# Counting above a found threshold: from kept counts of the search instead of a further count

## The chip, the cores and the metric

One Trainium2 chip, all 8 cores, one launch. Every core runs the same program on its own share of the tokens and needs nothing from the others. A core has TensorE (PE, matmuls into PSUM), VectorE (DVE), ScalarE (ACT), GpSimd (POOL), SyncE (SP, issues the DMAs), SBUF with 128 partitions and PSUM with eight banks. The time is device microseconds of the slowest core.

## The reference

One layer over 2048 tokens of width 1024: a sparse attention and a pooling branch side by side, an output projection, then a gated FFN with a convolution over three tokens, with RMS norms between. The change touches the choice of keys: every query takes the 256 keys of the highest index score.

```python
rel = jax.nn.relu(jnp.einsum("bqid,bsd->bqis", qi, k_idx).astype(jnp.float32))
score = jnp.einsum("bqi,bqis->bqs", wi.astype(jnp.float32), rel)
score = jnp.where(admissible[None], score, -jnp.inf)
vals, idx = lax.top_k(score, n_top)            # n_top = 256
valid = jnp.isfinite(vals)
c_sel = jax.vmap(lambda cb, ib: cb[ib])(c, idx)
logits = ... * scale - slopes * |qpos - idx|   # only over the chosen keys
p = jax.nn.softmax(jnp.where(valid, logits, -jnp.inf))
```

`top_k` breaks ties by the lower index, so the kernel needs for every query the value of the 256th score, and how many scores are above it.

## The kernel before

Each core owns two tiles of 128 queries, tile 0 early (1024 keys reach all that it may see) and tile 1 late (2048 keys), and a small set of rows for the two tokens ahead of each tile, which the convolution needs (the halo: 128 rows of 512 keys, four rows to a query). Their scores are `scA`, `scB` and `scH`, queries on the partitions. The stages follow one another: keys and latents of all tokens, index scores, the search for the threshold, the masks and the value stage (`value_steps`), output projection, FFN.

The search finds the 256th value bit by bit, on the 32 bits of the float cut into two halves: first 15 rounds over the upper halves (`his`), then 16 rounds over the lower ones (`los`), of those keys whose upper half is the one found. A round in `search` tests one threshold per query. For tile 0 ScalarE counts alone: `sign_sum` adds up the signs of 1024 keys less the threshold (`early_signs`), and VectorE derives the next `early_bias`. For tile 1 and the halo VectorE writes masks of 0 and 1 (`make_masks`, three instructions, the second and third beside PE's work), PE folds them to 128 columns each by matmuls with an identity (`fold_counts`, 16 and 4 matmuls into bank 6), and VectorE reduces the bank to a count (`late_counts`, into `cnt`). If the count is at least `least`, the bit stays. One more count stands before the first search (the negative scores, line 1567).

Behind each search the kernel wants to know how many keys are strictly larger than the value found. `larger` gets it as one more round: a bias shifted by one, three masks with `is_gt`, a sign sum, a fold and a reduce; `to_counts` puts the result in `taken`, and `leave` or line 1603 take it off `need`. That makes `ROUNDS = 34`: 1 + 15 + 1 + 16 + 1.

PE and ScalarE do other work between the rounds, the side work: the projections for pooling and queries, 88 steps of PE in all. `side_steps(n)` says how many steps are issued before fold n (13 (n+1) // 5 before), a written order, not a scheduler. ScalarE takes one piece of it per round at most, each after the round's sign sum (`side_work`). The last eight pieces are the query heads: ScalarE writes `qlH` and a copy `stage`, GpSimd subtracts to get `qlL` (line 523). Four heads stand behind the last sign sum. PE starts the value stage's logits when all heads are done.

After the second search VectorE counts the halo's ties (line 1600), PE adds them up over the four rows of a query (`before_summed`), and VectorE makes the selection of tile 0 (called mask A here: lines 1628, 1615, 1618, 1621, 1625), then starts on the logits and on mask B of tile 1, which begins with line 1640. All VectorE operations that depend on each other are joined by `link`, a semaphore that the next one waits for.

## Time and profile before

| | us |
|---|---|
| median of 3 runs | 625.37 (623.59 to 633.10) |
| the profiled execution, its own time | 627.37 |
| its span, slowest core (7) | 625.6 |
| spans of the eight cores | 616.7 to 625.6 |
| PE busy, share of the span | 546.8, 87% |
| VectorE busy | 468.7, 75% |
| ScalarE busy | 328.8, 53% |
| GpSimd busy | 102.7, 16% |

The page describes one execution on its slowest core. Busy shares are means over stages with different limits: in the FFN PE has nearly no idle time, in the search PE, VectorE and ScalarE take turns. The time itself is some 2 us more than the span. PEclk is the clock that TensorE was granted, 1.0 being full speed (2.4 GHz), 0.5 half of it (1.2 GHz).

### The profile page before, as it was taken

What the parts mean: (1) busy time and instruction counts of PE and PEld (TensorE: products, weight loads), DVE (VectorE), ACT (ScalarE), POOL (GpSimd) and SP (SyncE); (2) the same over time, 40 slices, a digit from 0 to 9 for tenths busy, and PEclk for the clock granted to TensorE, in tenths of its full rate; (3) what the DMA queues carried; (4) which work ended last, traced back from release to release, by engine and by line L of the source; (5) the groups of instructions that cost most, each with busy time, mean ns of one, the idle gap of its engine ahead of it and who ended that gap; (6) DMA issues with size and microseconds to landing.
All of it is one profiled execution on the core that took longest, in us unless ns stands there. A gap on an engine that the chain in (4) does not pass through costs nothing.

```text
span 625.6 us, 10082 instructions; the slowest of 8 cores (616.7 to 625.6 us)
## 1 busy us (share of the span) xinstructions
PE 546.8 (87%) x3757; PEld 479.2 (77%) x3757; DVE 468.7 (75%) x1045; ACT 328.8 (53%) x592; POOL 102.7 (16%) x69
## 2 busy tenths in 40 slices
PE   3898998788849763699899997999999999999994
PEld 3898885466637642587678887899999999999993
DVE  3599689978997898898867755647776777677684
ACT  2465447864424557355446544636455555555444
POOL 1000000003410123003000002622123332233300
PEclk9998999979998996899999989899999999999898
DMA  7971030021101400001100000453456555565301
GB/s 239 288 268 68 1 135 0 5 65 39 65 35 68 167 4 1 0 1 39 64 1 1 2 2 34 106 206 128 149 198 190 187 176 171 187 202 160 110 2 68
DMA packets 18337, 59.87 MB, mean 96 GB/s; under 512 B 2800, under 2 KB 3696, under 8 KB 18160
## 3 DMA queue, kind: packets, MB, share of 16 engines
q1 hardware_dynamic: 18288, 59.22, 28.9%
q8 instruction: 30, 0.49, 0.3%
q14 instruction: 19, 0.16, 0.1%
HBM read 58.17 MB, written 1.05 MB: 95 GB/s over the span
## 4 chain that ended last, share of the span: by engine, by line
PE 63%; DVE 26%; ACT 4%; issue 3%; DMA 2%; SPq 1%; DVEq 0%; ACTq 0%
PE ps L558 10%; PE ps L559 9%; PE ps L560 9%; DVE junk L1497 4%; PE ps L731 4%; PE ps L939 3%; PE ps L940 3%; PE ps L941 3%; PE ps L824 3%; PE ps L841 2%; PE ps L842 2%; DMA xq<-in_xq 2%; PE ps L648 2%; DVE cnt L1508 2%; PE ps L590 2%
## 5 line engine op out<-in xcount | busy, mean ns | idle before, releaser
L590 PE MATMUL ps<-wckR,xraw 128*128 128x192 f32 x256 | 50.5, 358 | 15.8 <-DVE wckR L1338 10.6
L731 PEld LDWEIGHTS ps<-junk,identB 128*128 128x128 bf16 x544 | 32.8, 102 | 40.1 <-DVE junk L1497 39.3
L731 PE MATMUL ps<-junk,identB 128*128 128x128 bf16 x544 | 39.6, 228 | 25.3 <-DVE junk L1497 25.0
L841 PE MATMUL ps<-pt,cL 128*128 128x256 f32 x192 | 52.6, 307 | 7.9 <-DVE pt L1734 7.9
L590 PEld LDWEIGHTS ps<-wckR,xraw 128*128 128x128 f32 x256 | 46.6, 210 | 16.1 <-issue 13.9
L1191 ACT ACTIVATE pt<-ps 128x512 fp32r<-128x512 f32 x48 | 28.8, 600 | 49.0 <-PE ps L824 49.0
L842 PE MATMUL ps<-pt,cH 128*128 128x256 f32 x192 | 48.4, 285 | 0.0
L509 POOL TENSOR_TENSOR wL<-wraw,wH 128x1024 fp32r<-128x1024 f32 x13 | 31.3, 2421 | 95.7 <-DVE scB L1625 47.2
L1734 DVE TENSOR_TENSOR pt<-ps,pt 128x512 fp32r<-128x512 f32 x48 | 33.1, 689 | 18.2 <-ACT pt L1191 17.9
L841 PEld LDWEIGHTS ps<-pt,cL 128*128 128x128 f32 x192 | 37.4, 195 | 9.4 <-DVE pt L1734 8.6
L984 ACT ACTIVATE wH<-wraw 128x1024 fp32r<-128x1024 f32 x33 | 34.7, 1057 | 17.9 <-PE ps L560 17.9
L558 PE MATMUL ps<-h2H,wL 128*128 128x260 f32 x152 | 43.4, 286 | 0.0
L560 PE MATMUL ps<-h2H,wH 128*128 128x260 f32 x152 | 43.1, 284 | 0.0
L559 PE MATMUL ps<-h2L,wH 128*128 128x260 f32 x152 | 43.1, 284 | 0.0
L509 POOL TENSOR_TENSOR wT<-rawK,wT 128x1024 fp32r<-128x1024 f32 x8 | 19.9, 2492 | 126.7 <-ACT wT L984 93.6
L1184 ACT ACTIVATE prob<-prob,nb 128x512 f32<-128x512 f32 x48 | 34.5, 718 | 10.0 <-DVE nb L1729 10.0
L1821 DVE SCALAR_TENSOR_TENSOR acc<-ps,cw,acc 128x256 f32<-128x256 f32 x44 | 21.3, 483 | 23.0 <-ACT acc L1252 23.0
L842 PEld LDWEIGHTS ps<-pt,cH 128*128 128x128 f32 x192 | 37.5, 195 | 0.0
L1115 ACT ACTIVATE junk<-lo,early_bias 128x1024 bf16<-128x1024 uint16 x17 | 19.6, 1151 | 29.7 <-DVE early_bias L1533 19.6
L824 PE MATMUL ps<-ident,prob 128*128 128x128 f32 x192 | 31.6, 290 | 3.0 <-ACT prob L1184 3.0
L824 PEld LDWEIGHTS ps<-ident,prob 128*128 128x128 f32 x192 | 22.6, 147 | 14.1 <-ACT prob L1184 11.8
L984 ACT ACTIVATE wT<-rawK 128x1024 fp32r<-128x1024 f32 x21 | 22.2, 1059 | 17.9 <-PE ps L560 17.6
(375 smaller groups left out, 1722.9 us busy)
## 6 DMA issues: line engine op xcount, KB each, us to landing
rawK<-in_w_up SPq DMA_DIRECT2D x25, 512.0 KB, 4.2
wraw<-in_w_up SPq DMA_DIRECT2D x19, 512.0 KB, 4.3
xraw<-in_x_keys SPq DMA_DIRECT2D x16, 512.0 KB, 8.8
wraw<-in_w_in SPq DMA_DIRECT2D x12, 512.0 KB, 3.3
rawK<-in_w_down SPq DMA_DIRECT2D x12, 512.0 KB, 4.1
wraw<-in_w_down SPq DMA_DIRECT2D x10, 512.0 KB, 4.1
wraw<-in_w_o SPq DMA_DIRECT2D x4, 512.0 KB, 3.5
rawK<-in_w_o SPq DMA_DIRECT2D x4, 512.0 KB, 7.8
```

The source lines that it names most:

```text
L509: G_.tensor_tensor(part_lo(u), raw(u), f(part_hi(u)), ALU.subtract).then_inc(w_lo_pool, 1)
L558: T.matmul(out, aL, bH, start=start, stop=False)
L559: T.matmul(out, aH, bL, start=False, stop=False)
L560: return T.matmul(out, aH, bH, start=False, stop=stop)
L590: ins = T.matmul(key_bank(t), key_tokens(t)[:, k], wckR[:, k], start=(k == 0), stop=(k == KT - 1))
L731: T.matmul(ps[:, 6, 0:P], identB[:], junks[1][:, i * P:(i + 1) * P], start=(i == 0), stop=(i == NT - 1))
L824: ins = T.transpose(out[:, i * P:(i + 1) * P], prob_row(n)[:, k:k + P], ident[:])
L841: T.matmul(out, cL[:, t], both, start=(t == 0), stop=False)
L842: ins = T.matmul(out, cH[:, t], both, start=False, stop=(t == 4 * quads(n) - 1))
L984: A.activation(part_hi(u), raw(u), ACT.Copy).then_inc(w_hi, 1)
L1184: A.activation(pr, pr, ACT.Exp, bias=nb[:, n % 4:n % 4 + 1], scale=2.0 ** -(n % H + 1), accum_out=lsum[:, (n // 4) % 2, n % 4, q:q + 1]).t ...
L1734: V.tensor_tensor(pt[:, k, 1], ps[:, 4 + tr.n % 2], f(pt[:, k, 0]), ALU.subtract).then_inc(tr_free, 1)
```

## The change

All counts of the rounds are kept: `cnt` becomes `cnts` (32 rounds of 3), `early_signs` gets 32 columns, ScalarE's sums going each to its own. A search that has found its value t has also tested t + 1 as its lowest failed threshold, or none failed. So the number of keys above t is the largest of the counts that fell short of `need`, or 0. `taken_above` computes this with four small operations, and `larger` and `to_counts` are gone. `ROUNDS` falls to 32 and `side_steps` deals 14 fifths of a step per round in place of 13.

```diff
-        ROUNDS = 34
+        ROUNDS = 32
         def side_steps(n):
-            return 13 * (n + 1) // 5
+            return 14 * (n + 1) // 5
...
-            def sign_sum(data, bias):
-                A.activation(junks[0], data, ACT.Sign, bias=bias, accum_out=early_signs[:]).then_inc(early_counted, 1)
+            def sign_sum(r, data, bias):
+                A.activation(junks[0], data, ACT.Sign, bias=bias, accum_out=early_signs[:, r:r + 1]).then_inc(early_counted, 1)
...
-                sign_sum((his if k < 16 else los)[0], early_bias[:])
+                sign_sum(k + 1, (his if k < 15 else los)[0], early_bias[:])
...
-            act.wait_ge(masked, 3 * 17 + 1)
+            act.wait_ge(masked, 3 * 16 + 1)
...
             def late_counts():
+                r = folds.n
                 dve.wait_ge(folded, folds.up())
-                link(V.tensor_reduce(cnt[:, 1:3], ps[:, 6, 0:2 * P].rearrange("p (r n) -> p r n", r=2), AXIS_X, ALU.add))
+                link(V.tensor_reduce(cnts[:, r, 1:3], ps[:, 6, 0:2 * P].rearrange("p (r n) -> p r n", r=2), AXIS_X, ALU.add))
+                return cnts[:, r]
...
+            def taken_above(first, n):
+                seen, fail = cnts[:, first:first + n], fails[:, 0:n]
+                link(V.tensor_scalar(seen[:, :, 0], early_signs[:, first:first + n], 0.5, 0.5 * KEYS[0], ALU.mult, ALU.add))
+                link(V.tensor_tensor(fail, seen, need[:].unsqueeze(1).to_broadcast([P, n, 3]), ALU.is_lt))
+                link(V.tensor_tensor(fail, fail, seen, ALU.mult))
+                link(V.tensor_reduce(taken[:], fail.rearrange("p n j -> p j n"), AXIS_X, ALU.max))
...
-            def larger(data, into):
-                early_post(V.tensor_scalar(early_bias[:], early_bias[:], -1.0, None, ALU.add))
-                make_masks(data, cand, zeros, ALU.is_gt)
-                to_counts(into)
...
             link(V.tensor_copy(upper[:], cand[:]))
-            larger(his, taken)
+            taken_above(1, 15)
...
-            larger(los, taken)
+            taken_above(16, 16)
             dve.wait_ge(before_summed, 1)
             link(V.tensor_tensor(need[:], need[:], taken[:], ALU.subtract))
```

On VectorE, between the first search and the second (from the copy of the found upper half to the first product with it), this stood before:

```order
L1578 COPY upper<-cand 128x3
L1549 TENSOR_SCALAR early_bias<-early_bias 128x1
L1497 TENSOR_SCALAR junk<-hi,cand,zeros 128x1024 x2
L1497 TENSOR_SCALAR junk<-hi,cand,zeros 128x512
L1513 TENSOR_SCALAR taken<-early_signs 128x1
L1508 TENSOR_REDUCE cnt<-ps 128x2
L1515 COPY taken<-cnt 128x2
L1581 TENSOR_TENSOR cand<-upper,turn_up 128x3
```

and this stands there now:

```order
L1582 COPY upper<-cand 128x3
L1523 TENSOR_SCALAR cnts<-early_signs 128x15
L1524 TENSOR_TENSOR fails<-cnts,need 128x45
L1525 TENSOR_TENSOR fails<-fails,cnts 128x45
L1526 TENSOR_REDUCE taken<-fails 128x3
L1585 TENSOR_TENSOR cand<-upper,turn_up 128x3
```

The wait for a fold by PE and for a sign sum by ScalarE went with the masks; four operations on small tiles took their place. Behind the second search the same seven instructions give way to the same four (with 16 and 48 columns), between the count of ties and `need - taken`.

On PE, early in the first search, the folds (`identB` and `GB`) and the steps of side work (`hF`, 292 columns) stood in this order, the first row being the fold of the count before the search:

```order
L731 MATMUL ps<-junk,identB 128x128 x16
L734 MATMUL ps<-junk,GB 128x128 x4
L701 MATMUL ps<-hF,wraw 128x292 x3
L731 MATMUL ps<-junk,identB 128x128 x16
L734 MATMUL ps<-junk,GB 128x128 x4
L701 MATMUL ps<-hF,wraw 128x292 x2
```

and stand now:

```order
L732 MATMUL ps<-junk,identB 128x128 x16
L735 MATMUL ps<-junk,GB 128x128 x4
L702 MATMUL ps<-hF,wraw 128x292 x3
L732 MATMUL ps<-junk,identB 128x128 x16
L735 MATMUL ps<-junk,GB 128x128 x4
L702 MATMUL ps<-hF,wraw 128x292 x3
```

One step moved from a later place to behind the search's first fold. Further on, four rounds in five carry three steps, before three in five.

## Rows read from the trace of the kernel before

**Rows 1.** The page: its first line, and the chain that ended last, by engine

```profile
span 625.6 us, 10082 instructions; the slowest of 8 cores (616.7 to 625.6 us)
...
PE 63%; DVE 26%; ACT 4%; issue 3%; DMA 2%; SPq 1%; DVEq 0%; ACTq 0%
```

**Rows 2.** Span and mean granted TensorE clock of two of the eight cores

```profile
core 0: 618.5 us, clock 0.953
core 7: 625.6 us, clock 0.944
```

**Rows 3.** Timeline between the searches: start, us, engine, line, [idle before <-releaser]

```profile
178.70 0.15 DVE L1549 TENSOR_SCALAR early_bias<-early_bias 128x1 f32<-128x1 f32 x1
...
181.37 0.16 DVE L1581 TENSOR_TENSOR cand<-upper,turn_up 128x3 f32<-128x3 f32 x1
...
187.64 0.61 PE L731 MATMUL ps<-junk,identB 128*128 128x128 bf16 x4 [6.04 <-DVE junk L1497]
```

**Rows 4.** Timeline behind the second search, the same columns

```profile
235.54 0.15 DVE L1549 TENSOR_SCALAR early_bias<-early_bias 128x1 f32<-128x1 f32 x1
...
237.60 6.12 POOL L523 TENSOR_TENSOR qlL<-stage,qlH 128x260 fp32r<-128x260 f32 x5 [4.78 <-ACT stage L1092]
...
238.39 0.65 DVE L1603 TENSOR_TENSOR need<-need,taken 128x3 f32<-128x3 f32 x1
...
239.46 0.99 DVE L1628 TENSOR_SCALAR eqA<-scA,vbits 128x1024 uint8<-128x1024 f32 x1
240.49 2.70 DVE L1615 TENSOR_TENSOR_SCAN rank<-eqA 128x1024 int16<-128x1024 uint8 x1
```

**Rows 5.** Small VectorE operations by line: busy us, mean ns | idle before

```profile
L1740 DVE TENSOR_REDUCE rl<-lsum 128x4 f32<-128x16 f32 x2 | 0.3, 166 | 0.0
...
L1698 DVE TENSOR_TENSOR oF<-oF,rH 128x32 f32<-128x32 f32 x1 | 0.2, 191 | 0.0
```

**Rows 6.** One line's instructions, from four lines: count, then ns min/median/max

```profile
L1618 DVE SCALAR_TENSOR_TENSOR tiem<-rank,need,eqm x2: 1276/1276/1277, 263.0 to 269.0; 128x1024 uint8<-128x1024 int16 x2
...
L1640 DVE TENSOR_SCALAR eqm<-scB,vbits x1: 1279/1279/1279, 254.6 to 254.6; 128x2048 uint8<-128x2048 f32 x1
...
L1615 DVE TENSOR_TENSOR_SCAN rank<-eqm x1: 4425/4425/4425, 255.9 to 255.9; 128x2048 int16<-128x2048 uint8 x1
...
L1533 DVE SCALAR_TENSOR_TENSOR early_bias<-early_bias,drop x31: 159/160/545, 132.6 to 232.4; 128x1 f32<-128x1 f32 x31
```

**Rows 7.** Timeline of PE in the first two rounds of the first search

```profile
133.56 2.17 PE L701 MATMUL ps<-hF,wraw 128*128 128x292 f32 x4
135.57 1.06 PE L731 MATMUL ps<-junk,identB 128*128 128x128 bf16 x16
```

**Rows 8.** Timeline, early in the second search: a PE row, then DVE: three rounds of masks

```profile
194.09 1.53 PE L703 MATMUL ps<-hF,wraw 128*128 128x260 f32 x6
...
190.77 1.32 DVE L1497 TENSOR_SCALAR junk<-lo,base,above 128x1024 bf16<-128x1024 uint16 x3
...
195.08 1.32 DVE L1497 TENSOR_SCALAR junk<-lo,base,above 128x1024 bf16<-128x1024 uint16 x3
...
197.79 1.33 DVE L1497 TENSOR_SCALAR junk<-lo,base,above 128x1024 bf16<-128x1024 uint16 x3
```

**Rows 9.** Timeline of DVE, core 1 (two rows), then core 7: mask A to mask B

```profile
243.39 1.23 DVE L1625 SCALAR_TENSOR_TENSOR scA<-eqA,distA 128x1024 f32<-128x1024 uint8 x1
...
252.23 1.28 DVE L1640 TENSOR_SCALAR eqm<-scB,vbits 128x2048 uint8<-128x2048 f32 x1
...
246.16 1.22 DVE L1625 SCALAR_TENSOR_TENSOR scA<-eqA,distA 128x1024 f32<-128x1024 uint8 x1
...
254.55 1.28 DVE L1640 TENSOR_SCALAR eqm<-scB,vbits 128x2048 uint8<-128x2048 f32 x1
```

**Rows 10.** Windows at the output projection, core 7, core 0: us, busy by engine, PEclk

```profile
404.00:408.00 4.00, 4.00 (x20) 4.00 (x20) 2.84 (x3) 1.78 (x3) 2.60 (x2) 0.50 1.01 346
...
404.00:408.00 4.00, 4.00 (x36) 4.00 (x35) 3.56 (x5) 2.24 (x5) 2.21 (x2) 1.00 0.97 308
```

More of the change, by code:

```diff
@@ L168, in program @@
         bits, chi, neg, vbits = [sb(n, [P, 3], U32) for n in ("bits", "chi", "neg", "vbits")]
-        cand, drop, cnt, least = [sb(n, [P, 3], F32) for n in ("cand", "drop", "cnt", "least")]
+        cand, drop, least = [sb(n, [P, 3], F32) for n in ("cand", "drop", "least")]
+        cnts, fails = sb("cnts", [P, 32, 3], F32), sb("fails", [P, 16, 3], F32)
         bases = [sb(n, [P, 3], F32) for n in ("base0", "base1")]
@@ L174, in program @@
         upper, need, taken, all_topk = [sb(n, [P, 3], F32) for n in ("upper", "need", "taken", "all_topk")]
-        early_bias, early_signs = sb("early_bias", [P, 1], F32), sb("early_signs", [P, 1], F32)
+        early_bias, early_signs = sb("early_bias", [P, 1], F32), sb("early_signs", [P, 32], F32)
         eqH = sb("eqH", [P, 1], F32)
@@ L1129, in _ @@
             act.wait_ge(lg_free, len(INDEX))
-            sign_sum(halves(0, 1), above_zero[:])
+            sign_sum(0, halves(0, 1), above_zero[:])
             act.wait_ge(rows_turned, 1)
@@ L1503, in early_post, with signs @@
                 early_posted.up()
+            def signs():
+                return early_signs[:, early_posted.n:early_posted.n + 1]
             def late_counts():
+                r = folds.n
                 dve.wait_ge(folded, folds.up())
-                link(V.tensor_reduce(cnt[:, 1:3], ps[:, 6, 0:2 * P].rearrange("p (r n) -> p r n", r=2), AXIS_X, ALU.add))
-            def to_counts(into):
-                dve.wait_ge(early_counted, 1 + early_posted.n)
-                V.tensor_scalar(into[:, 0:1], early_signs[:], 0.5, 0.5 * KEYS[0], ALU.mult, ALU.add)
-                late_counts()
-                link(V.tensor_copy(into[:, 1:3], cnt[:, 1:3]))
-            def early_change(scale):
-                link(V.tensor_scalar(drop[:, 0:1], early_signs[:], least[:, 0:1], scale, ALU.is_lt, ALU.mult))
+                link(V.tensor_reduce(cnts[:, r, 1:3], ps[:, 6, 0:2 * P].rearrange("p (r n) -> p r n", r=2), AXIS_X, ALU.add))
+                return cnts[:, r]
+            def early_change(scale):
+                link(V.tensor_scalar(drop[:, 0:1], signs(), least[:, 0:1], scale, ALU.is_lt, ALU.mult))
+            def taken_above(first, n):
[4 more added lines that the diff above has]
+                link(V.tensor_reduce(taken[:], fail.rearrange("p n j -> p j n"), AXIS_X, ALU.max))
             def search(data, top):
@@ L1539, in search @@
                                                 ALU.add, ALU.add))
-                    late_counts()
+                    cnt = late_counts()
                     steps = [mark(V.tensor_scalar(above[then][:, j:j + 1], cnt[:, j:j + 1], least[:, j:j + 1], float(1 << bit),
@@ L1566, in _ @@
             link(V.memset(all_topk[:], float(TOPK)))
-            to_counts(taken)
+            dve.wait_ge(early_counted, 1)
+            V.tensor_scalar(taken[:, 0:1], signs(), 0.5, 0.5 * KEYS[0], ALU.mult, ALU.add)
+            cnt = late_counts()
+            link(V.tensor_copy(taken[:, 1:3], cnt[:, 1:3]))
             early_change(1.0)
```

## The prediction

> **What bounds the kernel now.** I first read the spans of the cores, since the time is that of the slowest: core 7 with 625.6 us, while core 0, with the same program, needs 618.5 [rows 2]. Then the chain that ended last: 63% of it is PE and 26% VectorE [rows 1]. So the share of an edit has to be read in its own stage. The two searches lie between about 131 and 238 us. There the timelines show one loop, round after round: VectorE makes three masks, PE folds them by matmuls, VectorE reduces the fold and sets the next threshold. An ordinary round takes 2.71 us from mask to mask [rows 8]. Nothing in it overlaps the next round, so what is taken off VectorE between two rounds comes off the path. The change works at two such places, which I call the seams: behind the first search [rows 3] and behind the second [rows 4].
>
> **Seam 1.** From the start of the shift of the early bias (178.70) to the first operation that stays (181.37) there are 2.67 us [rows 3]: a bias, three masks, the fold, the reduce, a copy. In their place stand four linked operations: 15 columns, 45, 45, and a reduction of 45 to 3. A small operation costs 0.16 us for 3 columns [rows 3], 0.19 for 32, and 0.17 for a reduction of 16 [rows 5], so about 1 ns a column over 0.16: estimates 0.17, 0.21, 0.21 and 0.20. Linked operations start 0.04 us after one another's end (239.46 + 0.99 = 240.45, next at 240.49 [rows 4]). The sum is 0.79 + 4 x 0.04 = 0.95 us. Bounds: 0.8 if each costs what 3 columns do; 1.3 if the strided reads cost twice the columns. Gain 2.67 - 0.95 = **1.7 us**.
>
> **Seam 2.** From 235.54 to the start of `need - taken` at 238.39 there are 2.85 us [rows 4]. Afterwards the four operations (16 and 48 columns) follow the count of ties, which ends 0.08 us after 235.54: 0.08 + 0.95 = 1.0. Gain **1.85 us**. The new order also waits there for the matmul on the ties' counts (`before_summed`). It now stands right behind the last search fold on PE, is two short matmuls, and has the 0.95 us of the four operations as cover; without cover it would cost some 0.4 us at most, as nothing else stands before it.
>
> **ScalarE and GpSimd behind seam 2.** ScalarE loses one sign sum at each seam. More matters that GpSimd still has five query heads' low halves to make from 237.60, 6.12 us in all [rows 4]. VectorE operations beside them are longer: `need - taken` takes 0.65 where a like one takes 0.16 [rows 3]; the ties' test of scA takes 0.99 where its twin over twice the columns takes 1.28, so alone some 0.68; the scan takes 2.70 where twice its columns take 4.43, so alone some 2.29 (half of that and half of the 0.16 that is there for any size); the ranks' test of mask A is, by the code, the same operation as that of mask B at 1.28 alone [rows 4, 6]. I count 0.49 + 0.31 + 0.41 for the first three; the fourth begins while the last head runs and I give it 0.3. Together 1.5 us of collision. After the change the last search round already handles one of the five heads, and the other four no longer wait for the removed sign sum. They start some 5 us earlier in the program's order and end before the big operations of mask A begin. But now they collide with the small operations in front: the final thresholds, the bit operations and the four new ones. The update of the early bias shows the price of such a meeting: 0.16 us mostly, 0.55 at most [rows 6]. Four heads at up to 0.39 each are 1.6, at half of it 0.8. I take 1.0, so a net gain of **0.5 us**, bounds -0.1 and +1.5.
> The row says that an operation waits up to half a microsecond for a neighbour. The Trainium skill, SBUF — State Buffer, section SBUF: two separate sides, states the harder form: GpSimd and a VectorE operation with two SBUF inputs share a port pair by an exclusive lock for the whole instruction. By the waits at the maximum the 0.5 of gain becomes a loss of 0.1; by the mean it stays; the rule speaks for the first, and against the change.
>
> **What is given back.** The rounds fall from 34 to 32, and the side work's 88 steps are dealt at 2.8 in place of 2.6 per round. In the rows of the order, the fold of the first search round is followed by three steps in place of two. There PE is the late one: the two steps took 2.0 us (133.56 to 135.57; each step is two rows of the trace) and the next fold waited for them [rows 7]. One more costs between 0.5 (at full clock) and 1.0: I take **0.6 lost**. In later rounds three steps fit: they end at 194.09 + 1.53 = 195.62, as the first mask of the next round does, and that round still takes 2.71 [rows 8].
> Second, PE's clock. PE stands idle between the searches (6.04 us before 187.64 [rows 3]) and again before the value stage. After the change it makes the first two logits early, then is idle until mask A is done. On core 7 the stretch from mask A's last operation to mask B's first takes 254.55 - 246.16 = 8.39 us, on core 1, whose transposes ran longer at half clock, 252.23 - 243.39 = 8.84 [rows 9]. I take core 1's case: **0.45 lost**, bounds 0 and 1.
>
> **Sum.** 1.7 + 1.85 + 0.5 - 0.6 - 0.45 = 3.0 us. Everything behind (value stage, projection, FFN) is started by semaphores of this chain and moves up as a block; the weights' transfers are released by the same chain and move with it. The profiled execution took 627.37 us, its span 625.6; the sum would make it 624.4. The median of the three runs shown is 625.37, 2.0 below that execution, so the forecast for a median is 625.37 - 3.0 = **622.4 us**.
>
> **Rivals.**
> *The seams pay, the rest pays back.* Of the 3.55 us of the seams, collisions at the maximum (0.1 lost), one more side step at 1.0, the clock at 1.0 leave 1.45; a round at half clock at the start of the second search, which already takes 195.08 - 190.77 = 4.31 in place of 2.71 [rows 8], could take away another 1.6 if PE wakes one round later after its longer idle time. Result 624 to 625.5. For it speaks that PE's idle time between the searches grows by some 1.4 us; against it, that the clock was already low after the present one.
> *More than the sum.* If GpSimd's heads hide fully (+1.0), and the clock costs nothing (+0.45, +0.6 for the step), the gain is 5.0: 620.3. For it speaks that the four heads end before any long operation; against it the waits above.
> *Slower.* The slowest core decides, and core 7's extra 7 us over core 0 lie behind the change: in 404 to 408 us PE of core 7 got 0.50 of its clock and made 20 matmuls, core 0 got 1.00 and made 36 [rows 10]. Such a spell at 1.2 GHz, which starts after a short idle time in the output projection, costs half its length. If the shifted program met a further spell of that kind of over 6 us on the slowest core, the 3.0 us would be gone; with 8 us the time is 625.4 - 3.0 + 4.0 = 626.4. For it speaks that only some cores meet it, so its place is unsettled; against it, that the slowest core has met one already, and that the change removes nothing there.
> The Trainium skill, TensorE: Matmul & The Clock Gate, section What's actually happening, calls the gate binary and free-running, so which core meets it depends on phase: it makes this rival a lottery with prizes both ways, and the trace of cores 0 and 7 agrees.
> *The change doesn't do what it says* is excluded by the order: seven rows of PE and the two groups of masks are gone.
>
> **How the numbers follow.** Likeliest (2.0 to 4.0 us gained; 621.4 to 623.4): 0.5. More than the sum (619 to 621.4): 0.15. Paid back (623.4 to 625.4): 0.25. Slower than before: 0.1. The range 619.0 to 625.3 leaves out the slower case and the tail of the gain. A change of 2%, about what a measurement of this kernel can tell from no change, is 12.5 us: four times the sum and more than all that lies between the first search's last mask and seam 2's last copy without its rounds. Faster by over 2%: 0.01; within: 0.97; slower by over 2%: 0.02.
>
> **What would show it.** Seam 1, from the copy of the upper half to the first product, near 1.0 us; seam 2 the same; four small operations of 0.2 us each. GpSimd's last head done before the scan of mask A, and that scan at 2.3 us. Mask A to mask B near 8.8. The second fold of the first search later by 0.6 against its masks. Wrong would make it: a wait of VectorE on `before_summed`, small operations of 0.5 us all along, a third slow round in the second search, or ScalarE late with the distances of mask A.

## The result, and the profile after

The changed kernel takes 618.59 us in the median of five runs (616.98 to 633.63), the kernel before 625.37: the ratio is 0.9887, interval 0.9848 to 0.9926. A later comparison gave 616.87 us and 0.9876, interval 0.9857 to 0.9895. In some executions of either kernel the cores of a die, or of both, get a lower clock and the time is some per cent longer (here 630.63 and 633.63 us); ratios and means leave these out. So the change is faster by 1.1 to 1.2%, under the 2% that the forecast called a change, and the gain is 6.8 us where 3.0 was forecast. The range began at 619.0; the time lies below it.

The page of the profiled execution (617.36 us), its first line and the chain by engine, to be read beside [rows 1]:

```profile
span 615.6 us, 9992 instructions; the slowest of 8 cores (610.9 to 615.6 us)
...
PE 62%; DVE 27%; ACT 5%; issue 3%; DMA 2%; SPq 1%; DVEq 0%; ACTq 0%
```

The chain looks as before. What differs is the spread: span and mean clock of the slowest and the fastest core, against [rows 2]:

```profile
core 3: 610.9 us, clock 0.966
...
core 6: 615.6 us, clock 0.961
```

No core is above 615.6 us, and the slowest has a higher clock than core 0 of [rows 2].

Seam 1, timeline of VectorE on core 6 (start, us, engine, line, operation), against the first two rows of [rows 3]:

```profile
180.77 0.17 DVE L1582 COPY upper<-cand 128x3 f32<-128x3 f32 x1
180.97 0.18 DVE L1523 TENSOR_SCALAR cnts<-early_signs 128x15 f32<-128x15 f32 x1
181.18 0.21 DVE L1524 TENSOR_TENSOR fails<-cnts,need 128x45 f32<-128x45 f32 x1
181.43 0.21 DVE L1525 TENSOR_TENSOR fails<-fails,cnts 128x45 f32<-128x45 f32 x1
181.67 0.21 DVE L1526 TENSOR_REDUCE taken<-fails 128x3 f32<-128x45 f32 x1
181.91 0.16 DVE L1585 TENSOR_TENSOR cand<-upper,turn_up 128x3 f32<-128x3 f32 x1
```

From 180.97 to 181.91 are 0.94 us; forecast 0.95.

Behind the second search, the same core, against [rows 4]:

```profile
233.69 0.70 DVE L1551 TENSOR_TENSOR cand<-base,above 128x2 f32<-128x2 f32 x1
...
234.62 0.66 DVE L1595 CAST bits<-cand 128x3 int32<-128x3 f32 x1
...
237.07 0.22 DVE L1526 TENSOR_REDUCE taken<-fails 128x3 f32<-128x48 f32 x1
...
237.32 0.16 DVE L1607 TENSOR_TENSOR need<-need,taken 128x3 f32<-128x3 f32 x1
...
237.91 0.75 DVE L1632 TENSOR_SCALAR eqA<-scA,vbits 128x1024 uint8<-128x1024 f32 x1
...
238.69 2.29 DVE L1619 TENSOR_TENSOR_SCAN rank<-eqA 128x1024 int16<-128x1024 uint8 x1
```

The subtraction takes 0.16 us (0.65 before), the ties' test 0.75 (0.99), the scan 2.29 (2.70; 2.29 was the forecast for it alone). Ahead of them small operations pay for GpSimd's heads, most of all the sum of the last threshold, 0.70 us, and the copy of the bits, 0.66, where both kinds take 0.16 to 0.17 alone. The heads themselves, on the same core, and then those of the kernel before on core 7 (ns, shortest, median and longest):

```profile
231.29 3.97 POOL L524 TENSOR_TENSOR qlL<-stage,qlH 128x260 fp32r<-128x260 f32 x5 [1.92 <-ACT stage L1093]
```

```profile
L523 POOL TENSOR_TENSOR qlL<-stage,qlH x5: 732/735/2713, 237.6 to 241.0; 128x260 fp32r<-128x260 f32 x5
```

They end at 235.26, before the ties are counted. Before, the last one took 2.71 us, beside the scan of mask A, and the one ahead of it 1.18, beside the ties' test. Nothing waits for `before_summed`.

To find the rest I cut every core's trace into stretches at the same instructions. The table has means over the eight cores: two profiles of the kernel before, three of the changed one (the second and third were made as experiments, below).

| stretch, us | before | changed | difference | forecast |
|---|---|---|---|---|
| first search, from the turning of `hi` to the found half | 48.85 | 49.27 | +0.42 | +0.6 |
| seam 1, copy to first product | 2.87 | 1.15 | -1.72 | -1.7 |
| second search | 46.73 | 47.20 | +0.47 | 0 |
| found bits to `need - taken` | 4.25 | 2.71 | -1.54 | |
| from there to mask A's first operation | 1.07 | 0.58 | -0.49 | |
| mask A, first to last operation's start | 6.63 | 5.75 | -0.88 | |
| these three together | 11.95 | 9.04 | -2.91 | -2.35 |
| mask A's last to mask B's first operation | 8.77 | 8.47 | -0.30 | +0.45 |
| mask B to tile 0's first normalisation | 30.36 | 29.42 | -0.94 | 0 |
| from there to the FFN's norm (PE's first matmul with `ones`) | 114.90 | 114.66 | -0.24 | 0 |
| from there to the end | 221.05 | 219.48 | -1.57 | 0 |

The stretch between seam 1 and the second search is 5.67 us in both. The differences add up to -6.8 us; up to mask A's end they are -3.7, where -3.45 was forecast. Over many executions, the mean span of a core is 619.9 us before (29 executions, the two of the table not among them) and 612.9 after (9): 7.0 less. So the table holds the gain, and 3.1 us of it lie behind mask A, where the change touches nothing and a loss of 0.45 was forecast. Some 0.5 us of the last row are chance, though: only in the first profile of the kernel before, cores 4 to 7 have further slow stretches behind 470 us. Core 7 in one of them:

```profile
575.00:589.00 14.00, 14.00 (x86) 12.94 (x85) 9.10 (x17) 6.54 (x10) 4.78 (x2) 0.84 0.59 185
```

The four stretches behind mask A differ by the clock. In the windows at the output projection, where core 7 stood at 0.50 [rows 10], the changed kernel's slowest core has (us, busy time by engine, PEclk, DMA share, GB/s):

```profile
404.00:408.00 4.00, 4.00 (x36) 4.00 (x36) 2.51 (x4) 2.24 (x5) 3.19 (x1) 1.00 0.64 215
```

It has the full 2.4 GHz there, and so have all eight cores. Of the kernel before, cores 2, 6 and 7 had a spell at 1.2 GHz between 400 and 410 us.

### The profile page after: what moved, and what is told of

It reads as the page before. It is cut to its first block, busy times and chain, and to the rows that moved or that the text cites. A ratio compares the mean times of both kernels' runs of the same rounds, so it can differ in the third digit from the quotient of the medians.

```text
span 615.6 us, 9992 instructions; the slowest of 8 cores (610.9 to 615.6 us)
## 1 busy us (share of the span) xinstructions
PE 535.0 (87%) x3717; PEld 468.2 (76%) x3717; DVE 466.4 (76%) x1039; ACT 325.5 (53%) x588; POOL 100.3 (16%) x69
## 4 chain that ended last, share of the span: by engine, by line
PE 62%; DVE 27%; ACT 5%; issue 3%; DMA 2%; SPq 1%; DVEq 0%; ACTq 0%
PE ps L559 10%; PE ps L560 9%; PE ps L561 9%; DVE junk L1498 5%; PE ps L732 4%; PE ps L942 3%; PE ps L941 3%; PE ps L940 3%; PE ps L825 3%; DMA xq<-in_xq 2%; PE ps L842 2%; PE ps L649 2%; PE ps L843 2%; PE ps L591 2%; DVE cnts L1513 2%
## 5 line engine op out<-in xcount | busy, mean ns | idle before, releaser
L732 PEld LDWEIGHTS ps<-junk,identB 128*128 128x128 bf16 x512 | 31.1, 102 | 35.5 <-DVE junk L1498 34.9
L732 PE MATMUL ps<-junk,identB 128*128 128x128 bf16 x512 | 37.3, 229 | 22.2 <-DVE junk L1498 21.8
L1116 ACT ACTIVATE junk<-lo,early_bias 128x1024 bf16<-128x1024 uint16 x16 | 18.4, 1148 | 27.3 <-DVE early_bias L1540 17.9
L510 POOL TENSOR_TENSOR wC<-rawK,wC 128x1024 fp32r<-128x1024 f32 x9 | 21.6, 2397 | 53.1 <-DVE wC L1318 30.1
```

The source lines that it names most:

```text
L510: G_.tensor_tensor(part_lo(u), raw(u), f(part_hi(u)), ALU.subtract).then_inc(w_lo_pool, 1)
L732: T.matmul(ps[:, 6, 0:P], identB[:], junks[1][:, i * P:(i + 1) * P], start=(i == 0), stop=(i == NT - 1))
```

## The experiments

Ratios and intervals are against the kernel before on the same chip. A "spell" is a stretch at half clock near 400 us. Four stretches of the table are called first search, second search, value stage (mask B to the first normalisation) and tail (from the FFN's norm to the end). A letter for a theory means what the text of its own run says.

### One part alone: x1, x2, x3

x1 has the changed kernel's first seam and a full count behind the second search. It has 33 rounds, and `larger` stands in it again; of its edit, and of that of x2, only the call is shown:

```diff
-            taken_above(16, 16)
+            larger(los)
```

> Kept counts replace the extra count behind the first search only; behind the second search the further masks, fold and sign sum stand as before (33 rounds, 14 fifths of a step per round). Theory A (each seam pays for itself, the rest of the gain hangs on seam 2 and on when the query heads are done): seam 1 takes 1.15 us instead of 2.87, VectorE from the found bits to need takes 4.1 again, the operations of mask A stay slow (scan 2.7), about 2 us below before at most, 623. Rival B (the 3 us that the output projection and the FFN gained come with any kernel that has fewer rounds): 620 or less. Rival C (it was the luck of cores 6 and 7 in the profile of before): the run of before beside it is itself nearer to 622.

x2 has only the second seam changed, with 33 rounds too:

```diff
-            taken_above(1, 15)
+            larger(his)
```

> Kept counts replace the extra count behind the second search only (33 rounds, 14 fifths of a step per round). Theory A: found bits to need 2.7 us instead of 4.1 to 4.8, mask A 6.3 us instead of 7.8 (need to scA), and the stretch behind mask B's scan about 1 us shorter, since PE is silent there for a shorter time; about 4 us below before, 621. Rival B: the same as with the first seam alone. Seam 1 stays at 2.87.

x3 is the kernel before with the denser deal alone:

```diff
-            return 13 * (n + 1) // 5
+            return 14 * (n + 1) // 5
```

> The kernel before with 14 in place of 13 fifths of a step per round, nothing else. Theory A: the first search gets 0.5 us longer (one step more while PE is at half clock behind its first fold), the heads are done about one round earlier, which is worth up to 0.5 us at mask A: within 1 us of before, 625. Rival D: the deal of the side work carries much of the gain: 622 or less.

Measured: x2 618.71 and 619.43 us (626.85 in the median of all four executions), ratio 0.9908 (0.9865 to 0.9952). x1 and x3 got no times that can be compared (633.44 us, 1.0127, interval 1.0076 to 1.0179; 638.31 us, 1.0094, interval 1.0003 to 1.0185), so of them I use stretches and spans of single cores at the higher clock. In x1 seam 1 is 1.15 us, the second search 46.27, and from the bits to `need - taken` it is 4.8 to 4.9. In x2 seam 1 is 2.87, and the same way takes 2.22 us. Timeline of x2, core 6:

```profile
234.23 0.17 DVE L1604 CAST bits<-cand 128x3 int32<-128x3 f32 x1
...
236.44 0.16 DVE L1616 TENSOR_TENSOR need<-need,taken 128x3 f32<-128x3 f32 x1
```

With 33 folds, GpSimd's heads end before the bits, and none of these operations is longer than alone. The heads are paid for earlier: the second search of x2 takes 47.66 us, 0.9 more than before. So each seam gives what was forecast, on its own. Behind mask A: x3 is like the kernel before (8.84 us to mask B, value stage 30.5 to 30.9), x1 has 8.84 and 30.2 to 30.35, x2 has 8.4 to 8.9 and 30.1 on most cores, and only both seams together have 8.39 and 29.4. No spell is seen in the profiles of x1, x2 (all cores) and x3 (cores 0 to 5), with tails of 219.3 to 219.9 us. For x1 and x2 the other executions bear it out: one of 22 and one of 26 core spans has a mean clock of 0.956 or less, and the mean span is 615.7 and 615.3 us. For x3 they do not: 20 of 34 have, down to 0.946, and the mean span is 619.9 us, as in the kernel before. So each seam takes the spell away by itself, and that the deal does so is not shown.

### A shift alone: x4

The four operations behind the second search stand five times:

```diff
-            taken_above(16, 16)
+            for _ in range(5):
+                taken_above(16, 16)
```

> The changed kernel with its four small operations behind the second search done five times instead of once: the same result, four times 0.95 us later = 3.8 us, all else as in the changed kernel. Theory E (the gain behind the search is a matter of TensorE's clock spells, which do not depend on when the stage starts): 618.6 + 3.8 = 622.4, output projection to end 219.5 us on undisturbed cores. Rival F (an earlier start itself moves cores out of the half-clock spell in the output projection): the spell of cores 2, 6 and 7 comes back, 625 or more.

Measured 620.61 us in the profiled execution (the median of all four is 634.95, ratio 1.0007, interval 0.9911 to 1.0103: of no use for the time). The way to `need - taken` is 6.52 in place of 2.71 us, 3.81 more for 16 operations, 0.24 each with their links. All 3.8 reach the end (mean core span 616.8 against 612.9): mask A 5.75, to mask B 8.39 (seven cores of eight), value stage 29.4, tail 219.3 to 219.9 (core 2: 222.2). So what lies on this chain is worth its full length, and the better clock behind it is not given back (but for the spell of core 2) when the stages come 3.8 us later, as late as they did before the change. This tries one shift only, and the falls of the clock moved with it, as is told under "What remains open".

### The heads and the logits: x5, x7

In x5 ScalarE holds the last query heads until the bits are found, so that GpSimd meets mask A again:

```diff
             rounds.up()
+            act.wait_ge(found, 1)
             for _ in work:
```

> The changed kernel, but ScalarE holds the four query heads left behind the last search round until the value is found, so that GpSimd's low halves fall beside mask A again, as before the change. Theory A (collision, and TensorE's clock behind it): bits to need falls from 2.71 to 2.2 us, need to scA rises from 6.3 to 7.7, and the two stretches behind (scA to mask B 8.4 to 8.8, mask B to the first normalisation 29.4 to 30.4) grow back by 1.4; an undisturbed core needs about 2.3 us more than in the changed kernel. Rival B (mask A got faster by something else than the heads): need to scA stays at 6.3.

Measured 616.76 us (one run; before 624.14). Timeline of core 6, GpSimd and VectorE:

```profile
231.88 2.99 POOL L524 TENSOR_TENSOR qlL<-stage,qlH 128x260 fp32r<-128x260 f32 x4 [2.79 <-ACT stage L1093]
...
232.01 0.66 DVE L1525 TENSOR_TENSOR fails<-cnts,need 128x48 f32<-128x48 f32 x1
...
233.65 0.54 DVE L1608 TENSOR_TENSOR need<-need,taken 128x3 f32<-128x3 f32 x1
...
235.90 2.29 DVE L1620 TENSOR_TENSOR_SCAN rank<-eqA 128x1024 int16<-128x1024 uint8 x1
```

The four heads ended before mask A after all (at 234.87, its test starts at 235.11), so the run did not bring the old collision back, as it was meant to. It priced the other one. Behind the bits four small operations take 0.54 to 0.66 in place of 0.16 to 0.21. In return the copy of the bits takes 0.17, and the second search is 1.06 us shorter (46.14 against 47.20), as its last operations no longer meet GpSimd (the sum of the last threshold: 0.16 in place of 0.70). The clock behind it stayed good: 8.39, 29.40, 219.5.

In x7 PE's first logits wait until mask A's scan is issued, about as late as before the change:

```diff
             pe.wait_ge(stage_used, len(SIDE) - 8)
+            pe.wait_ge(logits_go, 1)
```

> The changed kernel, but PE starts the value stage's first logits only when VectorE has finished the scan of mask A (one more semaphore and a memset of 0.06 us), about where they began before; the heads are still done early. Theory G (a stretch of PE's work 6 us earlier changes how long PE stays at half clock behind mask A and behind the scan of mask B): scA to mask B goes from 8.4 back to 8.8, and mask B to the first normalisation from 29.4 to 30.4. Rival H (the gain there is from the collisions being over): both stretches stay as in the changed kernel.

Measured 618.45 us, slowest core 616.5. Timeline of PE, core 6, the wait is in the brackets:

```profile
237.92 0.77 PE L559 MATMUL ps<-cTH,qlL 128*128 128x512 f32 x1 [4.16 <-DVE eqH L1635]
...
242.34 0.80 PE L559 MATMUL ps<-cTH,qlL 128*128 128x512 f32 x1 [1.52 <-DVE mx L1729]
```

PE had no long idle time between the first logits and the next (1.52 us, 5.80 on core 6 of the changed kernel), and yet: 8.39 on six cores, value stage 29.39, tail 219.4. So the early logits don't bring the better clock, and the idle time behind them, for which the forecast charged 0.45, costs nothing either.

### The deal of the side steps: x6, x8, x10, x11

```diff
-            return 14 * (n + 1) // 5
+            return 13 * (n + 1) // 5 + max(0, min(3, (n - 8) // 6))
```

> The changed kernel with 13 fifths of a step per round as before, three steps added one by one between rounds 14 and 26 so that all 88 are dealt by the last. If the denser deal costs 0.6 us as forecast (a third step behind the first search fold while PE is at half clock), the first search is 48.4 us on all cores and the second stays at 47; if the deal costs nothing, both stretches are as in the changed kernel (48.4 or 50.0, by core; 46.9 to 47.8).

Measured 616.78 us (one run). First search 48.62, second 46.78, bits to `need - taken` 3.20, as two operations of this stretch meet GpSimd's heads in place of one. The first search has only two lengths in each kernel. In windows of 6 us at its start, core 2 and core 6 of the changed kernel:

```profile
132.00:138.00 6.00, 6.00 (x62) 4.84 (x63) 5.27 (x20) 6.00 (x9) 0.00 (x0) 1.00 0.28 87
...
132.00:138.00 6.00, 4.36 (x29) 3.74 (x30) 4.41 (x20) 4.82 (x7) 0.00 (x0) 0.72 0.00 0
```

Core 2 kept 2.4 GHz there and needed 48.38 us; core 6 fell to 1.2 GHz for a few us while the first rounds stood behind their steps, and needed 49.85. In the kernel before the two lengths are 48.4 and 49.5. So the third step costs nothing at full clock and 0.5 at half.

x8 aimed at both: no third step in the bad place (five steps earlier instead), and ScalarE takes two pieces in four late rounds, so that all heads are done in time:

```diff
-            return 14 * (n + 1) // 5
+            return 13 * (n + 1) // 5 + (5 if n else 0)
...
                 next(work, None)
+                if k in (24, 26, 28, 30):
+                    next(work, None)
             rounds.up()
```

> A version meant to beat both: five more steps of side work between the fold of the count before the search and the first search fold, where PE is idle (13 fifths per round from there), and ScalarE takes two pieces in rounds 24, 26, 28 and 30, so that the heads are done earlier. Expected: no slow first rounds (48.4 us or less for the first search on all cores), bits to need 2.2 us instead of 2.71, so 1 to 1.5 us below the changed kernel, 617.3. If the extra steps make PE late instead, the first round of the first search grows by up to 2 us and the time is that of the changed kernel or above.

Measured 620.06 us, ratio 0.9919 (0.9887 to 0.9951). The front did as meant: first search 48.36 on all cores, second 46.62, bits to `need - taken` 2.21. From the start of the first search to mask A's end it is 2.0 us shorter than the changed kernel. Behind it the clock took more: value stage 30.47, and six cores with a spell and tails of 223.2 to 223.3 us. The mean span of a core is 614.6 us, against 612.9 of the changed kernel. Windows of core 1:

```profile
396.00:404.00 8.00, 8.00 (x40) 8.00 (x40) 6.02 (x5) 4.53 (x9) 6.07 (x3) 0.53 1.01 276
404.00:408.00 4.00, 4.00 (x26) 4.00 (x25) 1.47 (x3) 1.50 (x3) 0.36 (x1) 0.66 0.34 134
```

There are 40 matmuls in 8 us; the changed kernel, second profile, core 5, has 67 in the same window:

```profile
396.00:404.00 8.00, 7.81 (x67) 7.62 (x65) 6.12 (x7) 4.10 (x9) 6.22 (x3) 1.00 0.84 230
```

x10 is x8 with the early steps alone.

> The changed kernel with the steps dealt as 13 fifths a round plus five put into the search's first round, and ScalarE's pieces left as they are (one a round). It is half of the tuned kernel x8, whose other half were two pieces of ScalarE in four late rounds. Search: 48.4 us for the first on all cores, as there. If the half-clock spells of x8 (8.84, 30.5 and a tail of 223.3 us) come from the steps of PE that are dealt sooner, they come again here, on most cores. If they come from ScalarE's pieces, so from heads that are done before the second search ends and logits that start at once, the stretches are 8.39, 29.4 and 219.5 us here, from the found bits to need lie 2.7 us or more, and the time is near 616.5 us. If neither half decides and it is a matter of the phase in which the launch falls, some cores show them and others do not.

Measured 619.2 us (626.65 in a second execution). First search 48.37 on all cores; value stage 29.4 on five and 30.1 to 30.3 on three; one core, the slowest, has a spell (223.24). Neither half of x8 decides alone: the third case of the expectation.

x11 joins x5 and x6.

> The two variants of the changed kernel that came out fastest, together: the query heads behind the last sign sum held until the bits are found, and the steps dealt as 13 fifths a round plus three in rounds 14 to 26. If what they saved adds up, the first search takes 48.4 us on most cores, the second 46.1 to 46.7, from found bits to need 3.1 to 3.2, and the rest is as in the changed kernel: the time is 615.5 to 616.5 us, ratio to before near 0.986. If the stretches at half clock come back (8.84, 30.4 and a tail over 221 us), as they did in x8 when the search was made shorter, it is 618 to 621 us. If the slowest core is set by when its first search starts, which spread by some 4 us between cores and launches, the time can differ from the changed kernel's by up to 1.5 us either way with the sums per stage as expected.

Measured 616.06 and 619.73 us. First search 48.92, second 46.0, no spell, 8.56 and 29.39. But the heads come still later and do meet mask A's first operation: 3.11 + 1.46 + 6.19 = 10.76 us for what takes 9.04 in the changed kernel. The savings don't add up.

### Program or launch: x9, x12, and the last pair

x9 is the kernel before unchanged, x12 the changed one unchanged.

> The kernel before, unchanged, profiled once more. Two theories on the roughly 3.2 us that the changed kernel gained behind mask A (0.26 from mask A to mask B, 0.87 from there to the first normalisation, 1.9 from the output projection on, as means over the cores). P: these stretches belong to the program and its order of work. Then they come again here: 8.84 us from mask A to mask B on most cores, 30 us or more to the first normalisation on most, and spells at half clock near 400 to 410 us on some cores (a tail over 221 us on at least one). L: they are drawn anew in each launch. Then the two first stretches come out as they like, 8.39 and 29.4 us on half of the cores or more, and no core need have a spell in the output projection; the tail is then 219.5 us on all. The stretches of the searches must be the same under both: seam 1 at 2.87 us, from the found bits to need at 4.1 or 4.8 us. The time stands at 622.5 to 625.8 us, as in the runs of this kernel so far.

> The changed kernel, unchanged, profiled once more, as counterpart to the second profile of the kernel before. P (the stretches belong to the program): from mask A to mask B 8.39 us on most cores, to the first normalisation 29.4, tail 219.5 on all, no spell at half clock near 400 us. L (they are drawn anew in each launch): 8.84 and 30.4 on several cores, or a spell near 400 us on one or more. The searches must repeat: seam 1 at 1.15 us, 2.71 from found bits to need, 0.58 for the ties' count behind it, 5.75 for mask A. Time 617.0 to 618.6 us under P; up to 622 with a spell on the slowest core.

Measured 622.76 and 616.27 us. x9: to mask B 8.84 on six cores, value stage 30.45 in the mean, spells on cores 2, 3 and 7 (tails 221.95, 223.42, 222.26). x12: 8.39 on six cores, value stage 29.45, no spell. Core 5 of both, mask B's first operation and the first normalisation; x9, then x12:

```profile
254.07 1.28 DVE L1640 TENSOR_SCALAR eqm<-scB,vbits 128x2048 uint8<-128x2048 f32 x1
...
284.87 0.70 DVE L1750 TENSOR_TENSOR ps<-ps,dgR 128x512 f32<-128x512 f32 x1
```

```profile
248.82 1.28 DVE L1644 TENSOR_SCALAR eqm<-scB,vbits 128x2048 uint8<-128x2048 f32 x1
...
278.24 0.70 DVE L1754 TENSOR_TENSOR ps<-ps,dgR 128x512 f32<-128x512 f32 x1
```

30.80 against 29.42 us for the same work. In windows over just these stretches, and at the place where the clock falls in them, the same two cores have:

```profile
254.07:284.87 30.80, 26.13 (x161) 22.20 (x160) 26.70 (x46) 13.93 (x32) 0.00 (x0) 0.89 0.00 1
...
258.00:260.00 2.00, 0.00 (x0) 0.00 (x0) 1.97 (x2) 0.04 (x1) 0.00 (x0) 1.00 0.00 0
260.00:262.00 2.00, 0.80 (x3) 0.80 (x4) 1.97 (x7) 0.00 (x0) 0.00 (x0) 0.58 0.00 0
```

```profile
248.82:278.24 29.42, 24.39 (x157) 20.57 (x156) 26.71 (x47) 13.92 (x32) 0.00 (x0) 0.94 0.01 1
...
254.00:256.00 2.00, 0.05 (x1) 0.05 (x1) 1.97 (x5) 0.00 (x0) 0.00 (x0) 1.00 0.00 0
256.00:258.00 2.00, 2.00 (x10) 1.90 (x11) 1.97 (x5) 0.81 (x2) 0.00 (x0) 0.60 0.00 0
```

PE makes nearly the same matmuls (161 and 157 records) in 26.1 and 24.4 us, at a mean clock of 0.89 and 0.94. The value stage has one stretch at half clock in both kernels; it lasts some 7 us on core 5 of x9 and 3 on core 5 of x12. It begins 6.3 us after mask B's first operation in x9 and 7.6 in x12. Which cores have a spell in the output projection changes from launch to launch; that some have, belongs to the kernel before. The other executions say the same of the clock as a whole, which spells and long forms both lower: of the kernel before, 89 of 232 core spans have a mean clock of 0.956 or less, of the changed one none of 72.

### PE's removed folds: x13, x14, x15

Is it PE's removed work that makes the difference? x13 lets PE make one unused fold (20 matmuls on the identity) behind the second search, x14 one between the searches; VectorE waits for neither. x15 is the kernel before with 18 of the 20 matmuls left out of both folds of `larger` (only the last of each sum is made, the argument says in which rounds); its counts above, and so the choice among ties, are wrong. First the edit of x13:

```diff
             T.matmul(ps[:, 7, 1:2], tri[:], eqH[:], start=True, stop=True).then_inc(before_summed, 1)
+            ghost_fold(1)
```

> The changed kernel, in which PE makes one more fold behind the second search (20 matmuls of 128 columns on the identity, result unused), started when the counts above have been taken. Nothing on VectorE waits for it. F: it is PE's removed folds that let the clock come and go differently. Then at least this one's stretches return: mask A to mask B 8.84 us and 30 us or more to the first normalisation on most cores, perhaps a spell near 400 us on some. G: what matters is when the heads and the logits stand against mask A, or nothing that a fold changes. Then 8.39, 29.4 and 219.5 us as in the changed kernel on most cores. Search, seams and small operations as in the changed kernel under both; time 616 to 619 us under G, 618 to 622 under F.

> The same ghost fold between the two searches instead, started when the counts above the first value have been taken; nobody waits for it. F: with it the stretches are those of the kernel that has only the second seam changed (x2): 8.4 to 8.8 us and 30.1 to the first normalisation on most cores, tail 219.4. G: 8.39 and 29.4 us on most cores, as in the changed kernel. The early rounds of the second search run at half clock in both kernels; if the ghost fold brought the clock up sooner, the second search would be shorter than the 47.2 us of the changed kernel by up to 1 us. Time 616 to 619 us.

The call in x15:

```diff
-                fold_counts()
+                fold_counts(n in (16, 33))
```

> The kernel before with its two counts above kept, but their folds cut to one matmul for each of the two sums (18 of 20 left out at each seam), so the counts above tile 1's and the halo's values are wrong and with them the selection's ties. VectorE still writes the masks and waits for PE. It is the reverse of the ghost folds. Seam 1 gets a little shorter, 2.3 to 2.87 us, and so does the way from the found bits to need. F: with PE's folds gone the later stretches become those of the changed kernel on most cores: 8.39, 29.4 and a tail of 219.5 us on all, time 618 to 621 us. G: they stay those of the kernel before: 8.84, 30.4 to 30.9, and a half-clock spell near 400 us on one core or more with a tail over 221 us; time 622 to 625 us.

Measured 617.18, 617.78 and 623.17 us. x13: 8.84 to mask B on five cores, but value stage 29.4 and tails of 219.3 to 219.6. x14: 8.39 on seven, 29.40, 219.5. x15: 8.39 to 8.84, 30.46, and spells on cores 1, 2 and 3. Window of its core 3:

```profile
404.00:408.00 4.00, 4.00 (x20) 4.00 (x20) 0.60 (x1) 0.20 (x1) 0.31 (x1) 0.50 1.04 313
```

So a fold of PE can bring back the 0.45 us from mask A to mask B (x13; I did not trace by what way). The value stage and the spell don't hang on the folds.

### A better version: x16 beside x17

x16 is x6 again, x17 the changed kernel, both on one chip.

> The changed kernel with the old deal of steps (13 fifths a round plus three in rounds 14 to 26), the variant with the shortest mean of core spans so far (612.5 us against 612.9 and 613.1 in two profiles of the changed kernel), now timed in five rounds beside the changed kernel. If the deal costs the changed kernel what its stages say (0.9 us in the first search and 0.45 in the second, less 0.49 behind it), the mean of the core spans lies 0.5 to 1 us under that of the changed kernel and the median time near 616.5 us, against 617.0 to 618.6. If the first search's 49.9 instead of 48.4 us only falls on cores that wait for something else later, or comes and goes with the start of the search, the two are equal within 0.5 us. Ratio to before 0.985 to 0.989.

> The changed kernel once more, unchanged, timed in five rounds on the same chip as the variant with the old deal. Its profile is a third look at the stretches behind mask A: 8.39 us on most cores, 29.4, tail 219.5 without a spell near 400 us if they belong to the program, as the second look had it. Median of its fast runs 617.0 to 618.6 us, ratio near 0.989.

Measured 617.00 us (615.72 to 622.90), ratio 0.9897 (0.9859 to 0.9935), and 616.87 us (615.66 to 617.68), ratio 0.9876 (0.9857 to 0.9895). The means of the core spans are 612.9 and 612.8. The old deal is no better: in these profiles it has 0.2 us less in the first search and 0.3 less in the second, and 0.49 more behind them. The third profile of the changed kernel has 8.39 us on all cores, 29.40, 219.45 and no spell. No version is shown to beat the changed kernel.

## Why the prediction was wrong, point by point

**Seam 1** was right: 1.72 us against 1.7, and its four operations at 0.18 and 0.21.

**Seam 2** was right: the four operations cost 0.94 us with their links, and nothing waited for `before_summed`.

**ScalarE and GpSimd behind seam 2.** The mechanism was right, and what was saved too: 0.49 on the subtraction, 0.24 and 0.41 on mask A's test and scan, and in the mean some 0.2 on its third operation (1.57 us on core 7, 1.28 now), 1.4 us where 1.5 was forecast. Mis-sized was what is paid, "I take 1.0": it is 1.06 at the end of the second search (x5) and 0.49 on the copy of the bits, 1.5 us. The step nets a loss of 0.1 and not a gain of 0.5. The waits are not at half the maximum of [rows 6], 0.39, but mostly at it or above (0.38 to 0.54 us): two operations in a row meet one head each (0.66 and 0.66 in x5, 0.70 us from one start to the next, where a head takes 0.73), and each of them ends within 0.07 us of its head's end.
The rule of the Trainium skill cited there (SBUF — State Buffer, section SBUF: two separate sides), of a port held for a whole instruction, agrees with this pace, and with the head that took 2.71 us beside a scan of 2.70. The sum by the maximum (a loss of 0.1) is the one that came true; I had weighed it too lightly.

**The denser deal** was right: +0.42 us in the first search against 0.6, but in another form. It is nothing on the cores that keep the full clock there and 0.5 on those that fall to half, where I had the bounds at 0.5 and 1.0. In the second search it added nothing that can be seen: with the heads' 1.06 taken off, the changed kernel needs 46.14 there, x1 46.27, and the kernel before 46.73. These 0.5 us gained go with seam 1 and were not forecast; they happen to make up for the heads. I did not trace them to a round. That up to mask A's end the forecast and the measured gain (3.45 and 3.7 us) lie so close is in part luck: the heads gave 0.6 less than forecast there, the first search 0.2 and the second 0.5 more.

**PE's clock behind mask A** is the step that failed: "I take core 1's case: 0.45 lost". Measured is 0.30 gained there, and with it 0.94 in the value stage, 0.24 up to the FFN's norm and 1.57 behind it, all forecast as moving "up as a block". Mask A to mask B was read rightly as having two lengths by the clock, 8.39 and 8.84. But most cores stood at 8.84 already, so there was little to lose: I charged core 7's loss and took the others for a floor, where the trace of before already held the other end: 8.39 on core 7, a value stage of 29.5 to 29.7 on three cores beside 30.4 to 30.9 on five, and core 0 with full clock where core 7 had half of it [rows 9, 10]. What no core of it held was both at once: the three cores with the short value stage were the three with the spell. The rival "more than the sum" let the clock cost nothing; it didn't let it give anything back. The rival "slower" named the very mechanism, with the sign turned: it called the spell a lottery of the launch, and allowed one more, never that the shifted program could lose the one it had. x9, x12 and x17 show that it belongs to the program. It also put all of core 7's extra time down to the one spell. Of the 6.4 us by which core 7's tail is longer than core 0's, such a spell is worth 2.7 (core 2 has it alone, 222.0 against 219.3); the rest are the slow stretches behind 470 us.

**What the forms have in common** shows when the granted clock is laid beside the stages, in the traces of all 19 profiles (152 cores). In the value stage the clock falls once on every core. Where it falls 4.8 to 6.5 us after mask B's first operation, it stays at 1.2 GHz for some 7 us and the stage takes 29.9 to 30.9 us; where it falls 6.6 to 8.3 us after, it stays there for some 3 us and the stage takes 29.2 to 29.7. There is no exception. It is alike at the FFN's norm. Its first matmul comes 11.8 to 12.9 us, or 27.6 to 27.8, after the clock's last fall on the cores with a spell; on those without, 12.9 to 13.7 or 26.8 to 27.3. (Cores 6 and 7 of x3, which are slow from 395 us on, are not counted.) So the length of a stage goes with the place in it where the clock falls, and an edit ahead of it can move that place.

**What remains open** is what keeps the falls at these places of a program from launch to launch; no run varied the place alone. Ruled out as causes are the place of the heads against mask A (x5), the early logits (x7) and PE's folds (x13 to x15, but for the 0.45 us). A shift of the later stages in time is not ruled out: with x4's 3.8 us the falls in the value stage come 7.3 to 8.1 us after mask B's first operation on seven cores, nearly where the changed kernel has them (7.6 to 8.0 on 23 of 24), so that x4 did not test another place. With the 2.0 us of x8, the other way, they come 5.3 to 6.5 us after it, and both losses are back. Shown is that each seam alone removes the spells (x1, x2) and that on most cores both are needed for the short value stage.

## What to carry to other kernels

Where a chain runs through one engine's small operations, the cost of an edit can be priced from the rows to 0.1 us, and it reaches the end in full as long as the clock's falls keep their places in the stages behind (x4, not x8). A small operation beside a run of GpSimd's should be charged the full wait, once per GpSimd instruction. Where PE has idle time, a later stretch can have a short and a long form by the granted clock: list both for every stretch from the cores of one profile, with the place in it where the clock falls, and let the range reach to all of them short as well as all long, for an edit ahead of them can move that place. Profile the kernel before twice ahead of believing that a half-clock spell is chance, and judge an edit by the mean of all core spans beside the slowest one's.

## What the runs showed of the hardware

A stretch has a short and a long form: 8.4 or mostly 8.8 us, 29.2 to 29.7 or 29.9 to 30.9 us, a tail of 219.5 or some 222 to 223.4 us, and for the last two which of them a core takes goes with the place where its clock falls. The same program took the same forms on most cores in each of its profiles, while the start of its first search moved by up to 4 us between cores. That a free-running clock gate would be tied to the program like this I had not expected; the Trainium skill, TensorE: Matmul & The Clock Gate, section What's actually happening, calls it free-running, and the spread over cores within one execution agrees, but the shares of the forms varied far less from launch to launch than I took from it: spells on three of eight cores in both profiles of the kernel before, on none of 24 in three of the changed one. And a kernel that was 2.0 us shorter up to mask A's end (x8) lost all of it and more behind, where nothing but the clock differed. Small VectorE operations beside a run of GpSimd's `tensor_tensor` (0.73 us each) took 0.54 to 0.70 us where they take 0.16 to 0.21 alone.
